# Scale and shift rows of two tiles at two post-norm boundaries, on VectorE instead of GpSimd

## What was changed

Tiles 4 and 5 of the boundaries `post0` and `post2` go from ScalarE and GpSimd to `dve_gain` on VectorE. VectorE does this step for tile n - 1 in the turn of tile n, between the two measurements and the scales of that turn. GpSimd keeps tiles 0 to 3. The wait before the second chunk's stash now asks for tile 3 of GpSimd (and, as before, for VectorE's last tile).

```diff
@@ stash_free @@
         if c:
-            on.wait_ge(*k.pool_gained.at(stage, TT - 3))
+            on.wait_ge(*k.pool_gained.at(stage, TPC - 1))
             on.wait_ge(*k.dve_gained.at(stage, TT - 1))
@@ Boundary.__init__ @@
-        self.on_pool = TT - 2 if from_u else 0 if fourier else TT - 1
+        self.on_pool = TPC if from_u else 0 if fourier else TT - 1
@@ act_boundary @@
-        if 0 <= new < TT - 2:
+        if 0 <= new < TT - 1 and b.by_pool(new):
             act_normed(k, act, on, b, new)
@@ dve_boundary @@
-        if TT - 2 <= gained < TT:
+        if 0 <= gained < TT and not b.by_pool(gained):
             gain(gained)
```

## The computation

```python
def layer_norm_affine(x, g, b):
    mu = mean(x); var = mean((x - mu) ** 2)          # over the features
    return (x - mu) * rsqrt(var + 1e-6) * g + b

def post_norm_residual(h, y, gate, g, b):
    return layer_norm_affine(ALPHA * h + gate * y, g, b)

for i in range(2):
    ...
    y = concat(conv, attention) @ w_out_mix if i == 0 else fourier_mix(u) @ w_out_fourier
    h = post_norm_residual(h, y, g1, ln_g[i, 0], ln_b[i, 0])
    u = layer_norm(h) * (1 + sc2) + sh2
    h = post_norm_residual(h, sq_relu_mlp(u, w1, w2), g2, ln_g[i, 1], ln_b[i, 1])
```

## Where the time went without the edit

| what | value |
|---|---|
| median of 3 runs | 3100.61 us (3098.48 to 3101.17) |
| the profiled execution's own time | 3096.79 us |
| span of the profiled execution | 3095.0 us |
| PE busy | 2981.4 us (96%) |
| DVE (VectorE) busy | 2301.1 us (74%) |
| ACT (ScalarE) busy | 1337.6 us (43%) |
| POOL (GpSimd) busy | 448.0 us (14%) |

### One profiled run, no edit

How to read it: one execution, slowest core, us unless ns; L and a number is a source line. 1 busy time by engine, 2 the same in 40 slices (tenths; PEclk the granted TensorE clock), 3 DMA queues, 4 the chain that set the end, 5 groups by cost and what they waited for, 6 DMA issues and landing times. The chain is left out here.

```text
span 3095.0 us, 35925 instructions
## 1 busy us (share of the span) xinstructions
PE 2981.4 (96%) x13947; PEld 2449.3 (79%) x13947; DVE 2301.1 (74%) x3060; ACT 1337.6 (43%) x2037; POOL 448.0 (14%) x636
## 2 busy tenths in 40 slices
PE   7999999989999999989999999998998999999998
PEld 2888888878888788868788877886777788888887
DVE  4758489577777978785887787877797777777575
ACT  4411287445333333652743333337328453333334
POOL 0021234441221000000421110002000112120000
PEclk9999999999999999999999999999999999999999
DMA  7478431222445753211154484422111234457422
GB/s 244 146 247 309 134 94 54 103 75 99 168 156 187 262 184 116 89 51 55 63 185 156 151 308 164 150 96 63 48 56 48 102 111 168 150 209 280 170 96 102
DMA packets 225524, 437.05 MB, mean 141 GB/s; under 512 B 17063, under 2 KB 113946, under 8 KB 225354
## 3 DMA queue, kind: packets, MB, share of 16 engines
q1 hardware_dynamic: 178042, 273.57, 26.2%
q0 software_dynamic: 45872, 155.94, 13.7%
q10 hardware_dynamic: 1440, 5.24, 0.5%
HBM read 318.30 MB, written 116.39 MB: 140 GB/s over the span
## 5 line engine op out<-in xcount | busy, mean ns | idle before, releaser
L650 PE MATMUL psum<-U_hi,page_r 128*128 128x512 f32 x1436 | 570.6, 397 | 23.6 <-issue 8.4
L651 PE MATMUL psum<-U_lo,page_r 128*128 128x512 f32 x1436 | 563.4, 392 | 0.0
L652 PE MATMUL psum<-U_hi,page_r 128*128 128x512 f32 x1436 | 563.0, 392 | 0.0
L650 PE MATMUL psum<-page_r,act_page_r 128*128 128x512 f32 x1320 | 516.8, 392 | 10.3 <-DVE page_r L661 10.3
L651 PE MATMUL psum<-page_r,act_page_r 128*128 128x512 f32 x1320 | 515.6, 391 | 0.0
L652 PE MATMUL psum<-page_r,act_page_r 128*128 128x512 f32 x1320 | 515.4, 390 | 0.0
L650 PEld LDWEIGHTS psum<-U_hi,page_r 128*128 128x128 f32 x1436 | 272.1, 189 | 89.6 <-DVE U_lo L661 15.0
L652 PEld LDWEIGHTS psum<-U_hi,page_r 128*128 128x128 f32 x1436 | 271.9, 189 | 57.4
L651 PEld LDWEIGHTS psum<-U_lo,page_r 128*128 128x128 f32 x1436 | 272.4, 190 | 54.0
L650 PEld LDWEIGHTS psum<-page_r,act_page_r 128*128 128x128 f32 x1320 | 248.6, 188 | 64.4 <-DVE page_r L661 13.4
L661 DVE TENSOR_TENSOR page_r<-page,page_r 128x1024 fp32r<-128x1024 f32 (+1 forms) x160 | 172.7, 1082 | 168.7 <-ACT page_r L656 166.6
(11 more groups left out here) (403 smaller groups left out, 5130.1 us busy)
## 6 DMA issues: line engine op xcount, KB each, us to landing
d_act_mlp<-page POOLq DMA_DIRECT2D x333, 256.0 KB, 3.7
act_land<-d_act_mlp SPq DMA_DIRECT2D x162, 512.0 KB, 3.7
pair_raw<-in_mlp_w_dram SPq DMA_DIRECT2D x28, 1024.0 KB, 5.4
page<-in_ada_w_dram SPq DMA_DIRECT2D x48, 512.0 KB, 5.1
ada_pad<-in_ada_w_dram POOLq DMA_DIRECT2D x48, 512.0 KB, 5.2
page<-in_w_in_dram SPq DMA_DIRECT2D x38, 512.0 KB, 4.6
even_raw<-in_mlp_w_dram SPq DMA_DIRECT2D x16, 1024.0 KB, 7.6
page<-in_mlp_w_dram SPq DMA_DIRECT2D x16, 1024.0 KB, 9.0
```

The costliest lines, as they stand in the source:

```text
L650: pe.matmul(out, l_hi, r_hi, start=start, stop=False, skip_group_check=read_between)
L651: pe.matmul(out, l_hi, r_lo, start=False, stop=False, skip_group_check=read_between)
L652: return pe.matmul(out, l_lo, r_hi, start=False, stop=stop, skip_group_check=read_between)
```

## Expected

VectorE was taken to set the pace at the two boundaries, TensorE to bound the products behind them. 2.2 us for tile 4 and 0.2 us for tile 5 at each boundary made 4.8 us, hence 3105.4 us, range 3102.3 to 3108.2.

## Timing with the edit

The edit hardly moved the run time (+0.16%).

The changed kernel takes 3105.29 us (median of 20 runs, 3099.94 to 3108.11), the kernel before, on the same chips, 3100.4 us (20 runs, 3094.78 to 3107.56). The ratio is 1.0016, with a 95% interval of 1.001 to 1.0023: between 3.1 and 7.1 us slower.

What follows compares the result with a forecast made beforehand.

Steps and rivals of the forecast that it cites:

- VectorE sets the pace: At both boundaries VectorE was taken as the limit, with only 0.34 us idle in a turn of about 5.4 us.
- what stands ahead of tile 7's addition in its order lies on the path: TensorE stands still 8.43 us until VectorE, working in order, adds tile 7, so work queued before that delays the next stage.
- The delay by tile 4: In tile 5's turn, 2.5 us more VectorE work, partly absorbed by 0.34 us idle, makes tile 6's addition some 2.2 us later.
- The remainder of tile 5: Before VectorE's low parts, where ScalarE sets the pace, tile 5's step is mostly hidden; 0.2 us is left at each boundary.
- The sum, 4.8 us: Tile 4's delay plus tile 5's remainder give 2.4 us at each of the two boundaries, 4.8 us in all.
- nothing gives this back: TensorE bounds the products behind the boundaries, so the 4.8 us lost there is not recovered later.
- GpSimd's and ScalarE's work was not waited for: Removing four GpSimd instructions of 2.41 us per boundary and two ScalarE normalisations gains nothing; GpSimd finishes tile 5 before VectorE asks.
- the second boundary works like the first: After the Fourier output product, VectorE has the same idle time and the same 2.4 us is lost as after the mixer's.

## Review

### Why the prediction was right

It forecast 3105.4 us and 3105.29 us was measured, and the mechanism is the one that it named. That the two agree to 0.1 us is luck: the delays that it added up measured 3.2 us and not 4.8 us, and the difference of the medians is only known to lie between 3.1 and 7.1 us.

**The main cause.** The change makes the kernel slower because tile 4's two instructions on VectorE stand in a turn that VectorE already nearly filled, and the start of the next stage waits behind that turn. VectorE needs 7.14 us for this turn, where TensorE delivers a tile every 5.44 us (a turn is the time from one tile's addition to the next). Everything behind it in VectorE's order, the addition of tile 6, its measurement and that of tile 4, comes late, ScalarE's turning of the first half starts 1.60 us late, and TensorE's next products with it, at both boundaries: 3.2 us. With tile 5 alone moved the kernel took 3100.15 us against 3100.66 us before, so leaving tile 4 where it was takes the cost away, within an interval of 2.8 us either way; with tile 4 alone moved it took 3104.66 us.

**That VectorE sets the pace, and that what stands ahead of tile 7's addition in its order lies on the path:** the second is right. The first holds only after the change, in the turn with tile 4's step: before it, VectorE waited 0.34 us for TensorE ahead of the additions of tiles 4, 5 and 6, so TensorE set the pace by a little. VectorE is busy for 74% of the span, TensorE for 96%, which says nothing of the boundary. There TensorE stands still for 8.43 us before the change and 8.54 us after it, until VectorE has added tile 7.

**The delay by tile 4, put at 2.2 us for each boundary:** too large; it is 1.70 us at the addition of tile 6 and 1.60 us at ScalarE's start. Part of this is the prediction's own sum. Two instructions of 1.28 us less a bias of 0.21 us are 2.35 us, where it went on with 2.5 us; less the 0.34 us of idle time ahead of the addition they give 2.0 us. The rest is a second wait inside the turn, which it missed: VectorE's second reciprocal, at 672.96 us before the change, started right behind ScalarE's square root (672.63 to 672.93), and with the step ahead of it the root has long been finished. With tile 4 alone moved, these are the first reciprocal and the addition of tile 6:

```profile
677.49 0.15 DVE L848 RECIPROCAL small<-small 128x1 f32<-128x1 f32 x1
...
678.13 1.27 DVE L1705 TENSOR_TENSOR H<-H,psum 128x512 f32<-128x512 f32 x2
```

They are 0.64 us apart, where it was 1.20 us before (672.51 to 673.71): the waits in the turn absorb 0.56 us of the step's 2.52 us, and not 0.34 us. With both tiles moved the distance is 0.38 us (681.69 to 682.07); the other 0.26 us is the bias of tile 5 (an instruction of 0.21 us), which VectorE then no longer works out in this turn. With the step placed at the end of the turn, behind those waits, tile 6 was added 2.09 us later than before and ScalarE started 2.0 us later.

**The remainder of tile 5, put at 0.2 us:** it is 0.00 us with both tiles moved, since from ScalarE's start to the addition of tile 7 it is 12.95 us before and after (12.96 and 12.98 us at the second boundary). With tile 5 alone moved the stretch between the additions of tiles 5 and 7 grew by 0.35 us at one boundary and by nothing at the other.

**The sum, 4.8 us:** the two delays make 3.2 us, and the medians differ by 4.9 us. In the two profiles it is 4.05 us from the first boundary's first addition to the end (10.7 us of span less the 6.65 us from before it), but not by the two delays alone. Behind the first boundary TensorE's first products ran at the lower clock for longer in the profile after. The granted clock is the third number from the end of a line of the windows view (share of full speed; behind it the DMA share and GB/s). In the first 5 us of the stage, in the kernel before, it is 0.70:

```profile
692.60:697.60 5.00, 5.00 (x16) 4.03 (x17) 4.74 (x13) 0.59 (x2) 0.00 (x0) 0.70 0.00 2
```

and in the kernel after, in the 5 us from 701.00, it is 0.51:

```profile
701.00:706.00 5.00, 5.00 (x12) 3.97 (x13) 4.74 (x13) 0.59 (x2) 0.00 (x0) 0.51 0.01 2
```

That is five more products at 0.43 us from start to start instead of 0.23 us, about 1.0 us, in this one profile.

Elsewhere it went the other way. Between the two boundaries TensorE, in the kernel before, waited 2.33 us (until 1028.63) for a low part that VectorE makes, and then ran for a while at 0.50; in the kernel after it waited 0.84 us there and 1.34 us a little later, and kept full speed. The kernel before:

```profile
1030.10:1033.50 3.40, 3.40 (x9) 2.63 (x8) 3.28 (x4) 2.94 (x3) 0.00 (x0) 0.50 1.02 414
```

The kernel after:

```profile
1032.00:1048.00 16.00, 13.81 (x60) 10.77 (x59) 15.84 (x14) 5.05 (x5) 0.00 (x0) 1.00 1.02 397
```

Ahead of this stretch the kernel after is 9.36 us behind (the same product starts at 1000.07 and at 1009.43), past it 7.44 us (1055.22 and 1062.66). So of what the first boundary cost, only 0.87 us is left at the second boundary's first addition (817.17 us from first to first addition before, 818.04 us after), and the other 3.18 us come behind it. In this pair something did give time back, against the prediction's "nothing gives this back"; that it is a rule is not shown, since with all six tiles moved 16.1 us at the boundaries came with 15.3 us in the medians. The prediction had none of these terms, and its too large delay stood in for them. Whether the clock adds or takes anything on average, and what makes up the rest of the 4.9 us, stays open: the interval reaches down to 3.1 us, so nothing more need be there.

**That GpSimd's and ScalarE's work was not waited for:** right. Taking it away shortened nothing on the path: VectorE's measurements take the same 1.29 and 1.23 us whether GpSimd works beside them or not. GpSimd's first stores of the rows began earlier, 1.31 us after the addition of tile 5 (676.24 us) where it was 10.97 us (679.24 us), and the next stage's products started 1.60 us later all the same. The Trainium skill, in "GPSIMD Engine Reference", section 3.1, has an elementwise operation of two tensors 1.96 times as long on GpSimd as on VectorE. This trace agrees nearly: 2.41 us against 1.28 us, 1.9 times, for a step of the same kind. The faster engine lost all the same, since the slower one had nobody waiting for it.

**That the second boundary works like the first:** right in size, not in the last link. There TensorE does not wait for the addition of tile 7; it works on the first product as the low parts come and last waits 0.57 us for the low part of a weight (0.62 us before), just ahead of that addition. It starts again at 1517.69 us, 24.72 us after the addition of tile 5, where it was 23.11 us (1485.46 to 1508.57): the same 1.6 us.

### What to carry to other kernels

Moving work to a faster engine is judged by the turn that it lands in: add up that engine's instructions between two hand-overs, count every wait inside the turn as slack and not just the one at its end, and what exceeds the period of the engine that feeds it is passed on, here 1.7 us of 2.5 us. The same two instructions cost 1.6 us in one turn and 0.35 us at most one turn later, where another engine set the pace. When single runs scatter by more than the effect, measure the distance between two instructions that bracket the change, not the span.

### What the runs showed of the hardware that was not expected

After its standstill at the first boundary TensorE ran at half speed, 1.2 of 2.4 GHz, for times that do not follow the length of the standstill. Its products, of 0.63 us each instead of 0.39 us, stayed slow for about 3.1 us after 8.43 us of standing still (before), 5.1 us after 8.54 us (after), 3.1 us after 9.41 us (tile 5 alone moved), 4.8 us after 6.31 us (tile 4 alone), 3.5 us after 6.74 us (all six tiles), and 5.7 us after 10.79 us (tile 4's step at the end of its turn). That is 7 to 13 slow products; at 0.20 us more for each, it is a scatter of up to about 1.2 us between profiles. The Trainium skill, in "TensorE: Matmul & The Clock Gate", section "What's actually happening", says that the number of slow matmuls varies between runs of the same kernel; no two profiles of one kernel here show that.

The clock fell behind a shorter wait too: with tile 4 alone moved TensorE waited 3.20 us for tile 3, and the 21 transposes behind that wait took 4.74 us at a granted clock of 0.50 (3.21 and 4.74 us at the second boundary); behind a wait of 2.13 us, with both tiles moved, they took 2.51 us at 1.00 (2.14 and 2.51 us at the second).
